# First feed-forward block in two phases, its second projection as seven products of half blocks over eleven tiles, sums of weights on GpSimd

### Which function is being tuned?

```python
x = x + 0.5 * swiglu(rms_norm(x, ffn1_norm), ffn1_w_in, ffn1_w_out)    # x 1024 x 1024, D_FF 2816
h = rms_norm(x, mix_norm)                # then one projection h @ w_in, mLSTM, sliding window
x = x + merged @ w_out                   # attention and memory attention, merged by gates
x = x + 0.5 * swiglu(rms_norm(x, ffn2_norm), ffn2_w_in, ffn2_w_out)

def swiglu(h, w_in, w_out):
    a, b = jnp.split(h @ w_in, 2, axis=-1)
    return (jax.nn.silu(a) * b) @ w_out
```

### Which lines change?

The block now runs in two phases. First all 22 hidden tiles are made: tiles 0 and 1 plainly (eight products of half blocks, no sums), 20 more by seven products in another order. Three of them accumulate in a PSUM bank on top of an earlier one (`skip_group_check`). The hidden values stay in float32: tiles 11 to 21 in SBUF (`q1`, `q2`), tiles 0 to 10 are written to DRAM (`spill`) and read back (`q3`, `q4`). Then the second projection runs over the whole hidden width: a pair of tiles (j, 11 + j) and the two halves of outputs and tokens form the 2x2 blocks of seven products, each over eleven j, which accumulate in four PSUM banks. `x` is read a second time from DRAM, and a product's banks are added to it during the next product. GpSimd makes all sums of weights, VectorE all rests of weights from the ninth unit on, and the sums and rests of hidden values. The squares of x for the first norm are added on GpSimd, and TensorE makes one matmul per half of the tokens of them, in place of eight. The split of x for the second norm begins within the last products. Memory is placed by fixed offsets; the stages behind are unchanged but for buffers and for which engine splits some weights.

```diff
-PRODUCTS = (      # of a tile; units were woven: in(2c), out(c-1), in(2c+1)
-UNITS += [("in", 2 * _c, _i) for _i in range(7)] + [("out", _c - 1, _i) for _i in range(4)] + [("in", 2 * _c + 1, _i) for _i in range(7)]
+PLAIN = 2
+INNER = ("P1", "P6", "P2", "P7", "P5", "P4", "P3")
+SUM_OF = {P7, P6, P5, P3}
+# (weight blocks (row, column)), sign, (hidden blocks (column, half of tokens)), sign, (outputs, signs)
+OUTER = (
+    (((1, 0), (1, 1)), 1, ((0, 0),), 0, (((1, 0), 1), ((1, 1), -1))),
+    (((1, 1),), 0, ((1, 0), (0, 0)), -1, (((0, 0), 1), ((1, 0), 1))),
+    (((0, 1), (1, 1)), -1, ((1, 0), (1, 1)), 1, (((0, 0), 1),)),
+    (((0, 0), (1, 1)), 1, ((0, 0), (1, 1)), 1, (((0, 0), 1), ((1, 1), 1))),
+    (((0, 0), (0, 1)), 1, ((1, 1),), 0, (((0, 0), -1), ((0, 1), 1))),
+    (((0, 0),), 0, ((0, 1), (1, 1)), -1, (((0, 1), 1), ((1, 1), 1))),
+    (((1, 0), (0, 0)), -1, ((0, 0), (0, 1)), 1, (((1, 1), 1),)),
+)
+M2, M4, M7, M1, M5, M3, M6 = range(7)
+HELD = 4
+def low_engine(j):
+    return "pool" if j < INNER_POOL_LOWS else "dve"      # INNER_POOL_LOWS = 8
...
 @block.sync
+            for tile in range(PLAIN, NF):
+                load_first(2 * tile)
+                load_first(2 * tile + 1)
+                if tile - 2 < HK:
+                    store_hidden(tile - 2)
+            for i in range(7):
+                for j in range(HK):
+                    for p in PARTS_OF[i, j]:
+                        load_part(p)                     # 128x512 of the weights, 8 slots
+                    if i == M2 and 3 <= j < 7:
...
+                        load_hidden(0, j - 3)
+                    if i == M2 and j >= 7:
...
+                        load_x1(X1_ORDER[j - 7])
+                    if i == M4 and 1 <= j < 3:
+                        load_hidden(1, j - 1)
...
 @block.gpsimd
-            for j in range(10, len(UNITS) + 1):
-                if j < len(UNITS):
-                    add_unit(pool, j)
-                rest_unit(pool, j - 1)
+            for j in SUM_ORDER:
+                if sum_engine(j) == "pool":
+                    add_unit(pool, j)
+                if j == J_OUT + HK * M5 + HK - 1:
+                    add_squares(0, 4)
...
 @block.tensor
+            def step(m):
+                i, j = divmod(m, HK)
+                hi, lo = unit_slot(J_OUT + m)
+                pe.wait_ge(*low_made(J_OUT + m))
+                pe.wait_ge(u_low, m + 1)
+                for d in range(4):
+                    if j == 0 and i >= 2:
+                        pe.wait_ge(x_added, added_through(i - 2, d))
...
+                    mm = passes(add_bank(i, d), hi[:, w], lo[:, w], u_his[m % HELD], u_los[m % HELD], j == 0, j == HK - 1)
+                mm.then_inc(unit_done, 1)
+            for tile in range(PLAIN):
+                plain_tile(tile)
+            for tile in range(PLAIN, NF):
+                for i in range(7):
+                    product(tile, i)
+            for m in range(7 * HK):
+                step(m)
...
 @block.vector
+            for j in range(J_SEVEN, NJ):
+                kind, x, i = unit_of(j)
+                if kind == "seven":
+                    after_product(x, i)
+                else:
+                    dve.wait_ge(unit_done, j + 1)
...
+                    if x and 4 <= i < 8:                 # the additions of the product before
+                        adds = [n for n, a in enumerate(ADDS) if a[0] == x - 1]
+                        share = len(adds) // 4
+                        for n in adds[share * (i - 4):share * (i - 3)]:
+                            add_out(n)
+                m = j + HELD - J_OUT
+                if m >= 0 and j + HELD < NJ and hidden_summed(m):
+                    sum_hidden(m)
+                if j + HELD < NJ:
+                    rest_unit(dve, j + HELD)
+                    if m >= 0:
+                        rest_hidden(m)
+                if kind == "out":
+                    if x == M5 and i < 4:
+                        split_x(i)
+                    if x == M6 and i < 4:
+                        split_x(4 + i)
+                    if x == M6 and i >= 7:
+                        split_x(1 + i)
```

More of the change, by code:

```diff
@@ L37 @@
 NF = FF // P
-NPAIR = NF // 2
+HK = NF // 2
 FG = 11
@@ L93, with unit_of @@
 PI_IN = 3.1415925
+PLAIN = 2
+INNER = ("P1", "P6", "P2", "P7", "P5", "P4", "P3")
+P1, P6, P2, P7, P5, P4, P3 = range(7)
+INNER_BANK = {P1: 0, P2: 0, P6: 1, P7: 1, P4: 1, P5: 2, P3: 2}
+SUM_OF = {P7, P6, P5, P3}
+T_ORDER = (P6, P7, P5, P4)
+HS_SUMMED = (P5, P6, P4, P7)
+OUTER = (
[7 rows of a table added]
+)
+M2, M4, M7, M1, M5, M3, M6 = range(7)
+J_SEVEN = 4 * PLAIN
+J_OUT = J_SEVEN + 7 * (NF - PLAIN)
+NJ = J_OUT + 7 * HK
+HELD = 4
+INNER_POOL_LOWS = 4 * PLAIN
+def unit_of(j):
+    if j < J_SEVEN:
+        return "plain", j // 4, j % 4
+    if j < J_OUT:
+        return "seven", PLAIN + (j - J_SEVEN) // 7, (j - J_SEVEN) % 7
+    return "out", (j - J_OUT) // HK, (j - J_OUT) % HK
@@ new lines, in seven_unit, with sum_engine @@
+def seven_unit(tile, i):
+    return J_SEVEN + 7 * (tile - PLAIN) + i
+def sum_engine(j):
+    kind, x, i = unit_of(j)
+    if kind == "plain":
+        return None
+    if kind == "seven":
+        return "pool" if i in SUM_OF else None
+    if len(OUTER[x][0]) < 2:
+        return None
+    return "pool"
+def low_engine(j):
+    return "pool" if j < INNER_POOL_LOWS else "dve"
+SUM_ORDER = []
+for _t in range(PLAIN, NF):
+    SUM_ORDER += [seven_unit(_t, _i) for _i in (P7, P6, P5, P3)]
+SUM_ORDER += [_j for _j in range(J_OUT, NJ) if sum_engine(_j)]
@@ new lines, with tile_of @@
+SUM_AT = {_j: _n for _n, _j in enumerate(SUM_ORDER)}
+SUM_COUNT, LOW_COUNT = {}, {}
+for _of, _count, _units in ((sum_engine, SUM_COUNT, SUM_ORDER), (low_engine, LOW_COUNT, range(NJ))):
+    _seen = {"pool": 0, "dve": 0}
+    for _j in _units:
+        _seen[_of(_j)] += 1
+        _count[_j] = _seen[_of(_j)]
+def tile_of(column, j):
+    return j if column else HK + j
+PARTS = []
+PARTS_OF = {}
+for _i, _m in enumerate(OUTER):
+    for _j in range(HK):
+        PARTS_OF[_i, _j] = []
+        for _row, _column in _m[0]:
+            PARTS_OF[_i, _j].append(len(PARTS))
+            PARTS.append((WOUT + tile_of(_column, _j), _row, J_OUT + HK * _i + _j))
@@ new lines, with added_through, added_last @@
+assert len(PARTS) == HALVES
+HALF_SLOTS = 2 * RAWS
+X_PARTS = ((0, 0, 2), (0, 2, 4), (0, 4, 6), (0, 6, KD), (1, 0, 4), (1, 4, KD))
+Q3_PARTS = ((0, 2), (2, 5), (5, 8), (8, HK))
+Q4_PARTS = ((0, 5), (5, HK))
+X1_ORDER = ((1, 0), (1, 1), (0, 0), (0, 1))
+ADDS = [(_i, _d, _c, _s) for _i, _m in enumerate(OUTER) for _d in range(4) for _c, _s in _m[4]]
+def added_through(product, d=3):
+    return max(n for n, a in enumerate(ADDS) if a[0] == product and a[1] <= d) + 1
+def added_last(k, t):
+    return max(n for n, a in enumerate(ADDS) if a[2] == (k // 4, t) and a[1] == k % 4) + 1
@@ L96, in win_block @@
+BY_READY = [(k, t) for k0, t in ((4, 0), (0, 0), (0, 1), (4, 1)) for k in range(k0, k0 + 4)]
+BY_HALF = [(k, t) for t in range(2) for k in range(KD)]
 def win_block(g):
@@ new lines, in hidden_block, with stored, first_loaded, part_there @@
+        def hidden_block(tile, t):
+            return (q1, q2)[t][:, tile - HK if tile >= HK else (tile + 1) % 3, :]
+        def stored(tile):
+            return u_stored[(tile + 1) % 3], 32 * len(range(tile % 3, tile + 1, 3))
+        def first_loaded(m):
+            return raw_loaded[m % RAWS], 16 * (m // RAWS + 1)
+        def part_there(p):
+            return part_loaded[p % HALF_SLOTS], 16 * (p // HALF_SLOTS + 1)
+        def block_half(m, k):
+            return raw[m % RAWS][:, half(k)]
@@ new lines, in unit_whole, with add_unit @@
+        def unit_whole(j):
+            return sum_of(j) if sum_engine(j) else unit_sources(j)[0][0]
+        def add_unit(eng, j):
+            n = SUM_AT[j]
+            if n >= 4:
+                before = SUM_ORDER[n - 4]
+                eng.wait_ge(*low_made(before))
+                kind, x, i = unit_of(before)
+                if kind == "seven" and i in (P7, P6):
+                    eng.wait_ge(*sum_made(seven_unit(x, {P7: P6, P6: P3}[i])))
+            (one, one_there), (two, two_there) = unit_sources(j)
+            eng.wait_ge(*one_there)
+            eng.wait_ge(*two_there)
+            kind, x, i = unit_of(j)
+            plus = OUTER[x][1] > 0 if kind == "out" else i == P5
+            eng.tensor_tensor(sum_of(j), one, two, ALU.add if plus else ALU.subtract).then_inc(unit_sum[sum_engine(j)], 1)
@@ new lines, in hidden_summed, with hidden_whole, hidden_sum_made, hidden_slot_free @@
+        def hidden_summed(m):
+            return len(OUTER[m // HK][2]) > 1
+        def hidden_whole(m):
+            return u_sums[m % HELD] if hidden_summed(m) else hidden_sources(m)[0][0]
+        def hidden_sum_made(m):
+            return u_sum, sum(map(hidden_summed, range(m + 1)))
+        def hidden_slot_free(m):
+            if m >= HELD:
+                return J_OUT + m - HELD + 1
```

(119 more changed lines are left out.)

1264 lines of the change are left out of this document (577 added, 687 removed), and 7 rows, old and new, of the table PRODUCTS.

### What does the profiler show before the change?

One profiled execution on the slowest core, in us unless ns is written; L12 is line 12 of the kernel. 1 busy time (PEld: TensorE's weight loads), 2 busy tenths in 40 slices (PEclk: granted clock), 3 DMA queues, 4 the chain that ended last, 5 costly groups with the idle time before them and its releaser, 6 DMA issues.

```text
span 1148.0 us, 12500 instructions; the slowest of 8 cores (1122.6 to 1148.0 us)
## 1 busy us (share of the span) xinstructions
PE 1085.4 (95%) x4610; PEld 841.1 (73%) x4610; DVE 807.6 (70%) x857; ACT 419.7 (37%) x654; POOL 628.0 (55%) x395
## 2 busy tenths in 40 slices
PE   5788999999999999999999999997699999998998
PEld 3447888888888888888888887776489867546776
DVE  6999586776768594958586776988942442246998
ACT  5643232413233232323231413713202464126674
POOL 5767493948486675758493946869210112003554
PEclk8999999999999999999999999999599877887999
DMA  8111021121212111102021122214105665689993
GB/s 232 38 37 56 19 74 37 37 74 37 74 37 74 37 55 52 59 19 92 19 74 38 37 74 74 75 55 121 50 19 162 187 202 165 198 258 312 313 328 128
DMA packets 32893, 115.61 MB, mean 101 GB/s; under 512 B 3633, under 2 KB 3762, under 8 KB 32706
## 3 DMA queue, kind: packets, MB, share of 16 engines
q1 hardware_dynamic: 32656, 114.67, 31.7%
q10 hardware_dynamic: 178, 0.15, 0.0%
HBM read 114.29 MB, written 0.52 MB: 100 GB/s over the span
## 4 chain that ended last, share of the span: by engine, by line
PE 77%; DVE 16%; issue 3%; ACT 2%; DMA 2%; SPq 0%; DVEq 0%; ACTq 0%
PE pair L770 22%; PE pair L771 21%; PE pair L772 21%; DVE unit_los L545 3%; PE pair L962 2%; PE pair L1146 2%; DVE wlo L545 2%; DVE hs_sums L1559 2%; DVE lrow L1743 1%; PE pair L1037 1%; DMA x<-in_xT 1%; DVE hs_lo L1566 1%; PE pair L1171 1%; DMA raw<-in_weights 1%; ACT hs_sums L1249 1%
## 5 line engine op out<-in xcount | busy, mean ns | idle before, releaser
L770 PE MATMUL pair<-hs_hi,unit_his 128*128 128x512 f32 x616 | 248.9, 404 | 29.7 <-DVE hs_lo L1569 10.2
L601 POOL TENSOR_TENSOR unit_sums<-raw 128x512 f32<-128x512 f32 x110 | 156.0, 1418 | 200.4 <-PE pair L772 191.0
L771 PE MATMUL pair<-hs_lo,unit_his 128*128 128x512 f32 x616 | 246.5, 400 | 0.0
L772 PE MATMUL pair<-hs_hi,unit_los 128*128 128x512 f32 x616 | 246.3, 400 | 0.0
L1543 DVE SCALAR_TENSOR_TENSOR x<-pair,x 128x512 f32<-128x512 f32 x176 | 119.4, 688 | 87.6 <-PE pair L772 87.6
L616 POOL TENSOR_TENSOR unit_los<-unit_sums,unit_his 128x512 fp32r<-128x512 f32 x110 | 172.7, 1580 | 12.3 <-ACT unit_his L612 12.3
L770 PEld LDWEIGHTS pair<-hs_hi,unit_his 128*128 128x128 f32 x616 | 117.8, 191 | 64.5 <-issue 16.7
L612 ACT ACTIVATE unit_his<-unit_sums 128x512 fp32r<-128x512 f32 x110 | 69.2, 629 | 250.2 <-POOL unit_sums L601 250.2
L616 POOL TENSOR_TENSOR unit_los<-raw,unit_his 128x512 fp32r<-128x512 f32 x88 | 135.9, 1549 | 27.4 <-ACT unit_his L612 23.6
L770 PE MATMUL pair<-u_hi,unit_his 128*128 128x512 f32 x352 | 140.3, 399 | 2.2 <-DVE x L1543 2.2
L771 PE MATMUL pair<-u_lo,unit_his 128*128 128x512 f32 x352 | 139.8, 397 | 0.0
(11 more groups left out here) (386 smaller groups left out, 1878.1 us busy)
## 6 DMA issues: line engine op xcount, KB each, us to landing
raw<-in_weights SPq DMA_DIRECT2D x207, 512.0 KB, 4.9
x<-in_xT SPq DMA_DIRECT2D x3, 1024.0 KB, 15.5
x<-in_xT SPq DMA_DIRECT2D x2, 512.0 KB, 7.2
memx<-in_memT SPq DMA_DIRECT2D x1, 1024.0 KB, 5.0
out_x<-y_out SPq DMA_DIRECT2D x2, 256.0 KB, 2.0
cst<-in_constants SPq DMA_DIRECT2D x1, 321.0 KB
p_sw<-in_pos ACTq DMA_DIRECT2D x1, 96.0 KB
cols<-in_columns SPq DMA_DIRECT2D x1, 34.0 KB, 2.2
```

The lines of the kernel that those rows point to most:

```text
L601: eng.tensor_tensor(unit_whole(j), one, two, ALU.add if PRODUCTS[UNITS[j][2]][1] > 0 else ALU.subtract).then_inc(unit_sum, 1)
L770: pe.matmul(dst, w_hi, m_hi, start=first, stop=False)
L771: pe.matmul(dst, w_hi, m_lo, start=False, stop=False)
L772: return pe.matmul(dst, w_lo, m_hi, start=False, stop=last)
```

### What were the times without the change?

| | us |
|---|---|
| median of 3 runs (lowest, highest) | 1132.88 (1131.64, 1134.95) |
| span of the profiled execution, slowest core (core 1) | 1148.0 |
| spans of its other cores | 1122.6 to 1146.0 |
| TensorE busy, core 1 | 1085.4 (95%) |
| VectorE busy | 807.6 (70%) |
| GpSimd busy | 628.0 (55%) |
| ScalarE busy | 419.7 (37%) |
| DMA | 115.61 MB, mean 101 GB/s |

### Did it help?

Run time went down by 3.5%.

Timed on the same chip, the changed kernel takes 0.9651 of the time before (95% interval 0.9632 to 0.9671). From a median of 1133.9 us before, that is 1094.3 us, 39.6 us less. Only executions and cores at the usual granted clock are compared here: of the four after, two (1094.1 and 1094.2 us) ran so throughout, and in the profiled one before cores 2 to 7 did, while cores 0 and 1 ran longer at a lower clock.

What follows compares the result with a forecast made beforehand. TensorE was taken to set the end of the first feed-forward block, with VectorE over it in parts of the second projection. 1132.9 - 25 (matmuls) - 25 (start) - 4 (last additions) + 26 (second projection) = 1105 us, range 1076 to 1142.

Steps and rivals of the forecast that it cites:

- two big gains: In the first feed-forward block: 25 us from 108 fewer matmuls and an estimated 25 us from the start.
- Fewer matmuls, -25 us: First feed-forward block: 2904 matmuls become 2796, 108 x 0.2325 = 25 us less on TensorE.
- The start, -25 us: Start of the first block: two tiles without sums keep TensorE busy; estimated 25 us back, norm matmuls included.
- The loss that I had read before, 46 us: First 150 us before the change: 445 of 645 possible matmuls, 46 us lost on inputs from VectorE and GpSimd.
- the removal of fourteen float32 norm matmuls: Start of the first block: fourteen of sixteen norm matmuls go, counted within the 25 us the start gives back.
- The second projection, +26 us: Second projection, first block: VectorE operations meeting GpSimd's put about 33 steps 0.8 us over TensorE's 2.79; 26 us charged.
- The strongest way to the other side: Second projection: every SBUF operation of VectorE takes 1.4 us, 77 steps 111 us longer than TensorE's, about 1190 us.
- The additions at the end, -4 us: End of the first block: last additions shrink from 16 with 16 splits before to 4 with 4, estimated 4 us.
- one costs 0.2325 us: First block's steady part: 430 matmuls in 100 us at full clock, so one matmul costs 0.2325 us.
- the forecast sum, -28: Whole kernel: 25, 25 and 4 us gained, 26 us charged for the second projection, 1132.9 becoming 1105 us.

### Why was the prediction right, and where it was not?

The forecast was 1105 us within 1076 to 1142, faster with a chance of 0.76; measured are 1094.3 us (ratio 0.9651, interval 0.9632 to 0.9671). The side and its two big gains were right; terms were missing on both sides and one had the wrong sign.

The main causes of the 39.6 us gained: a start that loses 25 us less, 108 matmuls fewer (25 us), and matmuls that are 0.0066 us cheaper (18.5 us), of which the second projection gives back 42 us in waits. On the pair of cores compared, to the last matmul of the first block, that is 25.2 + 18.5 + 24.9 + 4.6 (what the kernel before lost after 150 us in smaller pauses, and the changed one not) - 41.9 = 31.3 us, and that is what the trace shows. By medians over the cores another 10 us are gained behind the block.

- **Fewer matmuls, -25 us.** Right: 2904 become 2796, 108 x 0.2333 = 25.2 us. From 100 us on TensorE is busy without a pause up to 715 us in the kernel before, and up to the second projection in the changed one.
- **The start, -25 us.** I had reckoned that the first two tiles, made plainly, give TensorE work while the sums of inputs are made. The size was right. Against its matmul rate the kernel before had lost 150 - 407 x 0.2333 = 55.0 us by 150 us, the changed one 150 - 529 x 0.2267 = 30.1. (The loss that I had read before, 46 us, was too small: of the 445 matmul records 32 were the norm's.) Part of the reason was wrong: I counted the removal of fourteen float32 norm matmuls in. With those cut to 32 of 512 columns, the kernel before took 0.9984 of its time (0.9965 to 1.0004): they had filled pauses. With VectorE's twenty sums of inputs cut to 8 columns, it took 0.9908 (0.9879 to 0.9936), 10.4 us less. So inputs bound the start in part, and two plain tiles, which need none of the sums, cover their making. What this run shows is 10 of the 25 us. That the rest comes from this cover too is what the traces suggest; it was not run by itself.
- **The second projection, +26 us.** The mechanism was right and the size too small, 41.9 us of waits against TensorE's own 209.4. I had reckoned that operations of VectorE with both operands in SBUF meet GpSimd's and wait. With GpSimd's sums cut to 8 columns and every wait kept, the second projection took 223.4 us in place of 251.3, its last five products 151.3 in place of 179.7, and the kernel 1067.5 us: the meeting costs 28 us, and for this my 26 were near. The Trainium skill (SBUF — State Buffer, SBUF: two separate sides) says that the ports shared by the two engines are an exclusive lock, held for a whole instruction; by that rule the trace agrees, with 1.75 us for an operation that takes 0.68 alone and begins 0.07 us after one of 1.28 us on GpSimd. The other 12 us I had left out: in its first two products hidden tiles and x are read back through the queue of the weights, 9.6 MB in all. With four loads of x moved to later steps, those two took 65.0 us in place of 71.5.
- **The strongest way to the other side**, every such operation at 1.4 us and a kernel of 1190 us, did not happen: of three operations a step only one meets GpSimd, as GpSimd makes one sum a step and stands still otherwise (31.86 of 76 us busy).
- **The additions at the end, -4 us.** Wrong sign. From the last matmul of the block to the first operation on the gates' rows the kernel before took 25.2 us, the changed one 29.8. There VectorE has two splits of weights (3.2 us) and seven splits of x that meet GpSimd (1.63 us each) besides the four additions, and it stands 2.75 us for a root of ScalarE (before, it stood 4.53 us for another operation of ScalarE). What of this sets the 4.6 us was not tested.
- **Left out: the price of a matmul.** The step that failed is "one costs 0.2325 us", taken over to the changed kernel as a constant. The diff replaces the allocation of every tile by fixed offsets, and I read that as bookkeeping. In the kernel before the weights' units lie 128 bytes past a multiple of 1,024 bytes in their partition, their other operand at a multiple or 32 bytes short of one, and a matmul of 128x512 starts every 0.2333 us; in the changed one every tile that the first block's matmuls read lies at a multiple, and one starts every 0.2267 us. The kernel before with its units (and the staging buffers and constants beside them) 128 bytes lower, and no instruction changed, took 0.9898 of its time (0.9855 to 0.9941), with 0.2270 us for the matmuls concerned and 0.2333 for those whose other operand still lay 32 bytes short. The changed kernel with its units 128 bytes higher took 0.9753 of the time before instead of 0.9651; there, the steps of the second projection whose hidden operand had moved along still ran at 0.2267 us, and those whose operand had stayed at 0.2333. So it is the difference between the two operands' offsets that costs, not the distance from a multiple of 1,024. On 2796 matmuls the lower price is 18.5 us of TensorE's time; about 12 us of time were lost when the tiles were moved, less than the 18.5, as half the steps of the second projection kept the lower price and TensorE waits there anyway. The Trainium skill (TensorE: Matmul & The Clock Gate, Back-to-back issue gap) gives about 216 ns for isolated matmuls of 512 columns and about 131 for a sustained stream of weight loads and matmuls. This stream ran at 226.7 or 233.3 ns, far from the second figure and 5 to 8% above the first; the measurement decides here.
- **Left out: the stages behind.** From the gates' rows to the end the cores had taken 366.8 us in the median and take 356.8 now. About 4 of the 10 us lie between the output projection and the second feed-forward block, whose first matmul came 3.6 to 4.6 us after the last one of the projection and now comes 0.03 us after it; another 4 us or so lie in that block itself (109.7 to 110.8 us before, 105.0 to 108.4 now). The change also moved splits of weights for it from GpSimd to VectorE; whether this is the reason was not tested.

So the forecast sum, -28, is 11.6 us short of -39.6: 18.5 for the price of a matmul, 10 behind the block and 4.6 for smaller pauses were missing, against 16 us too little charged for waits and 8.6 for the last additions, which makes 8.5; the other 3 us are within the differences between cores. That 1094 came out as near to 1105 as it did is in part luck, as misses of 33 us on one side met 25 on the other. The second projection by seven products brings nothing yet: 251.3 us for 924 matmuls, where the 1056 plain ones had needed 1056 x 0.2333 = 246.4 us of TensorE.

### What carries over to other kernels?

Where a diff moves buffers, compare start-to-start times of the same matmul in both traces, not only counts and the granted clock; both operands of a matmul at the same offset from a multiple of 1,024 bytes, in place of offsets 32 or 128 bytes apart, were worth 3% of TensorE's time here. When matmuls are traded for element-wise work, sum up VectorE per step with GpSimd's operation added once wherever a handshake lets it start just ahead of an operation with both operands in SBUF. Work removed from an engine that has pauses at that point (the norm matmuls) gives nothing; ask first what ends its waits.

### What did the runs show of the hardware?

- Matmuls of 128x512 start every 0.2267 or 0.2333 us at the same granted clock of 1.00, by where their operands' tiles start in a partition. Offsets from a multiple of 1,024 bytes, weights and moving operand: 0 and 0, 0.2267 us (the changed kernel; 0.2270 in the first projection of the kernel before with its units moved down); 128 and 128, 0.2267 (the changed kernel with its upper tiles moved); 128 and 0, 0.2333 (the same run, and the kernel before); 128 and -32, or 0 and -32, 0.2333 (the second projection of the kernel before, as it was and with its units moved down). The blocks of weights within a unit start 512 bytes apart, so offsets that were equal up to multiples of 512 were fast, and the unequal ones slow. Other offsets were not tried, and the moving operand was not moved alone.
- An operation of VectorE with two operands in SBUF that starts 0.07 us after one of GpSimd (1.28 us) takes 1.75 us, 0.68 alone; one with an operand in PSUM keeps its time: in the kernel before one that began at 340.03 us, within an operation of GpSimd from 338.80 to 340.55, took 0.69 us.
- A load of 256 KB took 11.9 us to land (median of 15) in 35 us in which three of 1 to 1.5 MB were issued to the same queue and 304 GB/s flowed; over the whole kernel the median was 4.3 us.
